# Order of the query tiles in an attention phase: long and short sequence interleaved

### What does this kernel compute?

```python
def attend(blk):                      # blk: 128 queries of one sequence
    qn, qr = blk
    s = (jnp.einsum('bqhd,bkhd->bhqk', qn, k_nope) + jnp.einsum('bqhr,bkr->bhqk', qr, k_rope))
    p = jax.nn.softmax(s * MLA_SCALE, axis=-1)
    return jnp.einsum('bhqk,bkhd->bqhd', p.astype(v.dtype), v)
...
mixed = jnp.concatenate([o_mla * silu(gate_mla), o_pool * silu(gate_pool), o_gla * silu(gate_gla)], axis=-1)
return x + jnp.einsum('bse,ed->bsd', mixed, w_out)
```

### What does the change do?

The query tiles of a head are processed in the order 0, 1, 8, 9, 2, 3, 4, 5, 10, 11, 6, 7 in place of 0 to 11. Pairs still hold two tiles of one sequence. What was derived from the step number (which block's query part is needed, where the output is written) is now derived from the tile; the blocks of rotary queries are loaded in the order 0, 2, 1. The steps of the projections stay 5, 7 and 9.

```diff
-QUERY_TILES = [(f + n, f, count) for f, count in SEQ_TILES for n in range(count)]
+STEP_TILES = (0, 1, 8, 9, 2, 3, 4, 5, 10, 11, 6, 7)
+QUERY_TILES = [next((tile, f, count) for f, count in SEQ_TILES if f <= tile < f + count) for tile in STEP_TILES]
+BLOCK_ORDER = (0, 2, 1)
+FIRST_STEP = [min(g for g, tile in enumerate(STEP_TILES) if tile // 4 == b) for b in range(TB)]
+LAST_STEP = [max(g for g, tile in enumerate(STEP_TILES) if tile // 4 == b) for b in range(TB)]
...
-            for b in range(TB):
+            for b in BLOCK_ORDER:
                 load_rope(0, b)
             for h in range(HEADS):
-                for b in range(TB):
-                    if (h, b) == (HEADS - 1, 1):
+                for b in BLOCK_ORDER:
+                    if (h, b) == (HEADS - 1, BLOCK_ORDER[1]):
...
                     if h + 1 < HEADS:
-                        sp.wait_ge(scores_done, TILES * h + 4 * b + 4)
+                        sp.wait_ge(scores_done, TILES * h + LAST_STEP[b] + 1)
                         load_rope(h + 1, b)
...
                 if h >= 2:
-                    act.wait_ge(scores_done, TILES * (h - 2) + 4 * b + 4)
+                    act.wait_ge(scores_done, TILES * (h - 1))
...
-                    h, t = p // (2 * TB), (p % (2 * TB)) * PAIR
+                    h, t = p // (2 * TB), QUERY_TILES[(2 * p) % TILES][0] * P
...
-                if g % 4 == 0:
-                    pe.wait_ge(rope_loaded[g // 4], 16 * (h + 1))
-                    pe.wait_ge(turned_lo_ready, QUERY_END[h, g // 4])
+                b = tile // 4
+                if g == FIRST_STEP[b]:
+                    pe.wait_ge(rope_loaded[b], 16 * (h + 1))
+                    pe.wait_ge(turned_lo_ready, QUERY_END[h, b])
```

### What did one profiled run look like?

How to read it: one execution, slowest core, us unless ns; L and a number is a source line. 1 busy time by engine, 2 the same in 40 slices (tenths; PEclk the granted TensorE clock), 3 DMA queues, 4 the chain that set the end, 5 groups by cost and what they waited for, 6 DMA issues and landing times. The chain is left out here.

```text
span 846.0 us, 14631 instructions
## 1 busy us (share of the span) xinstructions
PE 767.9 (91%) x6092; PEld 644.0 (76%) x6092; DVE 416.4 (49%) x704; ACT 330.1 (39%) x574; POOL 195.1 (23%) x222
## 2 busy tenths in 40 slices
PE   5999999999999997999935899999999957999996
PEld 4896868787888876888824788788888845788885
DVE  3654776365555420144422566666666747433332
ACT  4441644344554422233111544444544553233321
POOL 2323126363464310324000000000000016233320
PEclk9999999999999998999976999999999987999999
DMA  6312021011112133211231000000033022555541
GB/s 237 123 51 69 26 86 50 27 40 65 51 40 77 64 114 137 55 58 44 58 128 63 13 14 14 13 26 13 14 112 138 1 68 82 173 175 174 174 136 50
DMA packets 39324, 64.53 MB, mean 76 GB/s; under 512 B 3520, under 2 KB 22368, under 8 KB 39264
## 3 DMA queue, kind: packets, MB, share of 16 engines
q1 hardware_dynamic: 33264, 49.51, 18.3%
q10 hardware_dynamic: 6000, 14.16, 4.5%
HBM read 44.00 MB, written 19.27 MB: 75 GB/s over the span
## 5 line engine op out<-in xcount | busy, mean ns | idle before, releaser
L77 PE MATMUL psum<-h_hi,z_w_hi 128*128 128x512 f32 (+1 forms) x480 | 184.5, 384 | 0.4 <-POOL z_w_lo L797 0.4
L79 PE MATMUL psum<-h_hi,z_w_lo 128*128 128x512 f32 (+1 forms) x480 | 178.5, 372 | 0.0
L78 PE MATMUL psum<-h_lo,z_w_hi 128*128 128x512 f32 (+1 forms) x480 | 178.1, 371 | 0.0
L77 PEld LDWEIGHTS psum<-h_hi,z_w_hi 128*128 128x128 f32 x480 | 91.8, 191 | 18.6 <-issue 2.2
L79 PEld LDWEIGHTS psum<-h_hi,z_w_lo 128*128 128x128 f32 x480 | 91.5, 191 | 16.2 <-issue 0.4
L78 PEld LDWEIGHTS psum<-h_lo,z_w_hi 128*128 128x128 f32 x480 | 91.8, 191 | 14.7 <-issue 0.7
L1672 ACT ACTIVATE a_weights<-psum,a_bias,mla_q_scale 128x1024 f32<-128x1024 f32 (+1 forms) x48 | 51.1, 1065 | 103.7 <-DVE a_bias L1711 103.7
L77 PE MATMUL psum<-o_w_hi,o_m_hi 128*128 128x512 f32 x192 | 76.3, 398 | 13.9 <-DVE o_w_lo L2009 13.3
L1890 POOL TENSOR_TENSOR mla_mixed<-mla_mixed,o_gate_first 128x512 f32 (+1 forms) x6 | 7.7, 1286 | 317.1 <-ACT o_gate_first L1925 317.1
L78 PE MATMUL psum<-o_w_lo,o_m_hi 128*128 128x512 f32 x192 | 75.7, 394 | 0.0
L79 PE MATMUL psum<-o_w_hi,o_m_lo 128*128 128x512 f32 x192 | 75.7, 394 | 0.0
(11 more groups left out here) (216 smaller groups left out, 1455.3 us busy)
## 6 DMA issues: line engine op xcount, KB each, us to landing
z_w_raw<-in_w_z_dram SPq DMA_DIRECT2D x17, 512.0 KB, 3.5
n_x_in<-in_x_dram SPq DMA_DIRECT2D x12, 512.0 KB, 3.8
gates_scratch<-z_gate ACTq DMA_DIRECT2D x24, 256.0 KB, 2.1
o_x_in<-in_x_dram SPq DMA_DIRECT2D x12, 512.0 KB, 3.6
out_dram<-o_y ACTq DMA_DIRECT2D x12, 512.0 KB, 3.0
o_w_raw<-in_w_out_dram SPq DMA_DIRECT2D x8, 512.0 KB, 9.1
rope_scratch<-p_rope_split SPq DMA_DIRECT2D x12, 256.0 KB
a_q_rope<-rope_scratch SPq DMA_DIRECT2D x12, 256.0 KB, 2.6
```

The costliest lines, as they stand in the source:

```text
L77: nc.tensor.matmul(out, a_hi, b_hi, start=first, stop=False)
L78: nc.tensor.matmul(out, a_hi, b_lo, start=False, stop=False)
L79: return nc.tensor.matmul(out, a_lo, b_hi, start=False, stop=last)
```

### How fast was the old version?

| what | value |
|---|---|
| time, median of 3 runs | 846.65 us (846.35 to 846.93) |
| profiled execution: its own time, its span | 847.75 us, 846.0 us |
| TensorE matmul busy | 767.9 us (91%) |
| VectorE busy | 416.4 us (49%) |
| ScalarE busy | 330.1 us (39%) |
| scores matmuls (line 1765), first and last start | 460.0 us, 677.6 us (weight load) |
| mean granted TensorE clock | 0.97 of full speed |

### What happened to the run time?

The edit cost 0.56% of the run time.

| what | before | after |
|---|---|---|
| median, 14 runs each in the comparison | 846.88 us | 851.5 us |
| ratio to before, 95% interval | | 1.0056 (1.0038 to 1.0075) |
| span of the profiled execution | 846.0 us | 850.5 us |
| mean granted TensorE clock in it | 0.970 | 0.968 |
| attention: first exponential to last transposes of an output | 226.2 us | 229.5 us |

The account below looks back on a forecast made before the run. TensorE was taken as the limit, but not alone: it waits on a ring of two in-order engines. Terms 2.1 + 3 x 0.1 + 0.3 = 2.7 us won, taken as 2.4 us, gave 844.2 us, range 842.0 to 847.0.

Parts of the forecast that it names:

- What bounds the phase: Attention phase: TensorE limits, not alone; its 20 waits for turned_lo come from a ring of two in-order engines.
- The start of the phase: Waits for turned_lo at long steps 3, 4 and before the first projection: of about 3.3 us, 1.2 remain, 2.1 won.
- The projections of later heads: Waits before the first and second projection in later heads: shrink by about 1.2 us a head.
- Step 2 of later heads: A long turn meets a short pair's value products at step 1, step 2's transposes come early: 1.1 us more.
- 3 x 0.1: Later heads' term in the sum: 0.1 us won in each of three, from shorter projection waits against the step 2 cost.
- way to slower: New wait at step 1 to 2 and longer one at step 8 cost 1 us more in each of four heads: 848.2 us.
- The drain: Near the phase's end two long tiles are drained, whose longer products cover part of the latency: 0.3 us won.

### Why was the prediction wrong?

The prediction was 844.2 us, 2.4 us faster than the 846.65 us it started from, range 842.0 to 847.0 us. The kernel took 851.5 us against 846.88 us, ratio 1.0056 (1.0038 to 1.0075), so the direction was wrong.

The attention phase has 12 steps for each of four heads, one for each tile of 128 queries; a long or short tile is one of the long or the short sequence, and a pair is two such tiles.

The main cause: in the new order TensorE idles longer in the attention phase, because at several places it has less work of its own while transposes wait for a long tile's results. Those results come from ScalarE and VectorE, which split each transposed tile into a high and a low part (turned_hi, turned_lo) and work in order. The phase grew from 226.2 to 229.5 us in the profiled executions, and the waits for turned_lo and for the low part of a projected query (a_q_lo) from 10.6 to 16.1 us. By the rows of the traces the added waits are of three kinds:

- The value products of a short pair (1.4 us) in place of a long pair's (2.9 us) at step 7 of a head: waits of 1.00 us in each of the three heads with projections, and 1.79 in place of 0.36 us in the last head, 4.4 us in all.
- The scores of a short tile in place of a long one at step 2 of the three later heads, with a long tile's split in place of a short one's just before: 1.80 in place of 0.37 us, 4.3 us in all. With the old order put back in the head that follows, so that its scores at step 2 are long again, the wait was 0.67 us: 1.1 of the 1.4 us a head are the short scores.
- The end of the phase, where no scores are left and two long tiles are still to be split: 3.05 in place of 2.08 us in the old order throughout, 1.0 us.

Against these 9.7 us stand 4.9 us of waits that went away (2.0 us at the start, 1.1 us in each of the two middle heads, 0.7 us in the last), and six fewer waits, which I estimate at 0.25 us each. That comes to the 3.3 us measured. That the idle time is TensorE's lack of work is shown by a kernel with the short pairs' value products computed twice, some 11.5 us more TensorE work: the phase grew by 2.6 us only in the new order and by 6.8 us in the old one, and the new order's waits of 1.80 us shrank to 0.37 us.

- **What bounds the phase: right.** The prediction named TensorE plus a ring of in-order ScalarE and VectorE work (maximum, exponential, turned_hi, turned_lo), with waits for turned_lo as the thing a new order moves. All new waits but those named a_q_lo are on exactly that, and a_q_lo belongs to the same ring: it is the split of the projection that took the PSUM bank the transposes need. In the last head, which has no projection, the transposes one step later wait for turned_lo instead (1.79 us).
- **The start of the phase: right.** Of about 3.3 us of waits 1.2 us were to remain, 2.1 us won. The three waits are 3.03 us in the trace and 1.02 us of them remained, 2.0 us won. With the new order in head 0 alone the phase was 1.8 us shorter (224.4 us); that figure already holds the new wait of 1.0 us at step 7 of that head, which the prediction had not priced.
- **The projections of later heads: right size, one of two places.** The waits before the first and the second projection were forecast to shrink by 1.2 us a head. Those before the first, 0.70 + 0.38 us, are gone (1.1 us); the second projection's 0.37 us stayed.
- **Step 2 of later heads: right mechanism, too small.** A long turn beside a short pair's products, and transposes that come up early, were forecast to cost 1.1 us more; 1.80 - 0.37 = 1.4 us came. The early transposes, behind short scores, are 1.1 us of it and the long turn 0.3 us.
- **The failed step: the sum of "3 x 0.1" us for the later heads.** The sum left out the short pair's products of step 7, which stand ahead of long transposes: +1.0 us in heads with projections, at step 7 itself, and +1.4 us in the last, at step 8. The prediction named a longer wait at step 8 only in its way to slower, and the 848.2 us it gave there are still 3.3 us below the measured time. It also gave the last head the balance of the others, though that head has no projection whose wait could be saved. Measured: 0.8 us lost each for heads 1 and 2 (226.0 us with the new order in heads 0 to 2, 224.4 us with it in head 0 alone), where 0.1 us was to be won.
- **The drain (the steps behind the last scores): wrong sign.** 0.3 us were forecast as won, with the longer products of two long tiles covering latency. The waits there are 3.05 us, against 1.93 us with the old order in the last head, and they hardly changed when the short pairs' products were doubled (1.23 + 0.76 + 1.02 us). The last head and the drain together cost 3.5 us, more than the whole 3.3 us of the phase.
- **Not foreseen: the granted clock behind the phase.** In the profiled execution it fell to half speed again from about 713.7 to 717 us, and the stretch from the end of attention to the end took 157.7 us in place of 156.5 us. With TensorE kept busy at the start of that stretch by transposes that nobody reads, the clock stayed at full speed and both orders took 157.6 us. By these traces, one of each kernel, 1.2 of the 4.5 us between the profiled spans are the clock. The second fall came after a wait of TensorE of 0.92 us and within one of 1.27 us. The Trainium skill, TensorE: Matmul & The Clock Gate, section Part 1, says that the clock gate follows how busy TensorE has been recently and that its effect differs between runs of one kernel. Both agree here: the granted clock was 0.50 in the idle stretch from 700 to 704 us, and the mean granted clock of the new order's runs in the ratio goes from 0.964 to 0.972.

The range was too narrow for a sum of differences between waits of 0.4 to 1.8 us at some 20 places: two places, step 7 left out (4.4 us of waits) and the drain taken the wrong way (1.3 us), are most of the way from 2.7 us won to 3.3 us lost. The new order is not bad everywhere: kept in heads 0 to 2, with the old one in the last head, the phase takes 226.0 us, level with the 226.2 us of the old order.

The Trainium skill, Perfetto Trace Analysis, section Optimization Strategy, says that regimes with different limits may be improved by interleaving them. Here long and short tiles were interleaved, and it held for the first head alone (-1.8 us) and not for the other heads (+1.6 us for the two middle ones, +3.5 us for the last with the drain); the measurement decides.

### What carries over to other kernels?

When heavy and light items are reordered in a software pipeline, the items that meet at one time are of different ages: write out, for each step, which item each stage works on, and compare the filler (here the scores of the newest tile and the value products of tiles four and five steps older) with the latency that it has to cover (the split of the item just before). A light filler beside a heavy latency makes a wait, and it has to be looked for in every kind of filler and at every light item, not only at the first. Price the fill, the middle and the drain each on its own, and the last head apart if its stage list differs.

### What did the runs show of the hardware?

After the attention phase the granted clock can fall a second time, with TensorE in short waits between products, and stay low into the full work behind them. In the new order the fall begins at about 713.7 us and the last wait ends at 714.17 us. With the new order in heads 0 to 2 it is about 707.7 and 708.25 us, with the products doubled about 714.8 and 714.87 us. With the new order in head 0 alone the fall comes at about 710.5 us, 0.7 us after that wait has ended. It appears in the traces of both kernels with the new order in all heads and no filling, and of both with it in some heads (700 to 720 us; the rest of the span behind attention 157.7 to 158.2 us), and in neither trace of the old order without filling, plain or doubled (156.5 and 156.4 us). The stretch from 708 to 712 us with the new order in heads 0 to 2, columns as above:

```profile
708.00:712.00 4.00, 3.75 (x11) 3.01 (x12) 2.17 (x4) 2.10 (x3) 1.36 (x2) 0.61 0.00 0
```

The instructions of that stretch are the same in all six, and its start moves by up to 10 us. Six single traces do not settle whether the order decides it or the moment at which the waits fall; that stays open. A difference of 0.1 to 0.2% between two versions of this kernel can thus be nothing but the clock (1.2 of 850 us is 0.14%).

Transposes alone held the clock at full speed: the filling is nothing else, and from 700 to 704 us, with 40 of them and no product, the granted clock was 1.00, where without filling it was 0.50 in the same stretch.
